# An encoder layer on one core: the first expert pair of the mixture takes up to 128 slots per expert in one pass

### What is the reference?

```python
a = rms_norm(h, g_ffn_norm)
g_val, g_idx = top_k(softmax(a @ w_group_router + b), 1)     # one of 4 groups
e_val, e_idx = top_k(softmax(el_of_that_group), 2)           # two of its 8 experts
gate = g_val * e_val / sum(e_val)
for e in range(32):
    hdn = silu(a @ w_gate[e]) * (a @ w_up[e])                # 1024 -> 256
    y = y + combine[:, e:e+1] * (hdn @ w_down[e])            # 256 -> 1024
out = h + y
```

### What was edited?

Pair 0 is taken out of `run_pairs` and gets a function `first_pair` of its own on each engine. Its main and its overflow set no longer hold slots 0 to 63 and 64 to 127 of both experts: the main set holds slots 0 to 127 of expert 0, the overflow set slots 0 to 127 of expert 16. Each gate, up and down product of this pair is then 128 columns wide and reads its expert's weights once. Further passes (`beyond`) run only from slot 128 on. The overflow set is always used for pair 0, so all counters start at 1, and pair 0's count subtracts 1 + 64.

For this the second block of the slot product is done with the first: `more_slots(4)` earlier, the first 32 columns of both blocks of tile 5 in `first_slots`, the other 96 of both in `last_slots`. VectorE writes the indices in six pieces instead of two and two. GpSimd gathers main, overflow, pair 1 and pair 2 rows in this order, all ahead of the slot-table writes. SyncE holds pair 2's up and down loads back until both of pair 0's gathers have landed (before: only its down loads, and one gather). The selection of tile 4's experts on VectorE goes ahead of the last residual add. In every pair GpSimd gathers the rows of pair j+3 ahead of the row writes of pair j, and the overflow writes are waited for ahead of the next use of their buffer instead of at once. `store_gates` of the last tile follows the first copies on ScalarE. Of the clock-keeping products, 8 + 40 become 16 + 8 + 8.

```diff
+        H_BANK = (3, 7)
@@ run_pairs
-            for j in range(4):
+            for j in range(1, 4):
@@ passes_counter
-            eng.reg_mov(before, 0)
+            eng.reg_mov(before, 1)
+            def beyond(again):
+                todo = eng.value_load(counts_i[0:1, 3, 0:1], min_val=0, max_val=PASSES - 2)
+                with eng.If(todo > 0):
+                    with eng.Fori(0, todo) as p:
+                        again(eng.snap(before))
+                        eng.reg_add(before, before, 1)
@@ sync
-            load_pair(sp, 2, 2, range(4))
+            load_pair(sp, 2, 2, range(2))
             sp.wait_ge(main.gathered[0], 16)
-            load_pair(sp, 2, 2, range(4, 6))
+            sp.wait_ge(over.gathered[0], 16)
+            load_pair(sp, 2, 2, range(2, 6))
             sp.wait_ge(more_mm, NT)
             sp.wait_ge(gates_stored, 16 * NT)
-            sp.wait_ge(idx_done, 13)
+            sp.wait_ge(idx_done, 16)
@@ tensor
+            def first_slots():
+                pe.wait_ge(slot_a_done, 2 * NT - 1)
+                pe.wait_ge(slot_b_done, 2 * NT - 1)
+                slot_product(NT - 1, 0, 0, slice(0, 1), False)
+                pe.wait_ge(slot_a_done, 2 * NT)
+                slot_product(NT - 1, 128, 1, slice(0, 1), False).then_inc(slot_mm, 1)
             def last_slots():
                 pe.wait_ge(slot_b_done, 2 * NT)
                 slot_product(NT - 1, 0, 0, slice(1, 4), True).then_inc(slot_mm, 1)
+                slot_product(NT - 1, 128, 1, slice(1, 4), True).then_inc(more_mm, 1)
@@
-            for i in range(1, last - 1):
+            for i in range(1, last):
                 more_slots(i)
             pe.wait_ge(h_done, 2 * NT)
-            keep_clock(8)
             ranks(last)
-            last_slots()
+            first_slots()
+            keep_clock(16)
             pe.wait_ge(pos_done, NT)
             pe.matmul(ps[:, 6, 128:128 + E], ones_bf, m_sum[:, 0, :], start=True, stop=True).then_inc(total_mm, 1)
-            pe.wait_ge(idx_done, 5)
-            more_slots(last - 1)
-            more_slots(last)
-            keep_clock(40)
-            pe.wait_ge(counts_done, 1)
+            keep_clock(8)
+            pe.wait_ge(idx_done, 6)
+            last_slots()
+            keep_clock(8)
@@
+            def first_pair():
+                wide = ((main, 0), (over, 1))
+                for g in range(2):
+                    for q, lane in wide:
+                        if g == 0:
+                            pe.wait_ge(q.x_act, 1)
+                            pe.wait_ge(q.x_dve, 1)
+                        pe.wait_ge(part_in[2 * g + lane], 16)
+                        for k in range(KD):
+                            mm = pe.matmul(ps[:, GU_BANK[q.o], g * FH:(g + 1) * FH], xT[:, q.o, k, :], w_gu(0, 0, lane, k, g),
+                                           start=(k == 0), stop=(k == KD - 1))
+                        mm.then_inc((q.g_mm, q.gu_mm)[g], 1)
+                gather_transposes(main, g_rows[:, 1, :], main.gathered[1], 1)
+                hidden_transposes(main, 0)
+                hidden_transposes(over, 0)
+                for q, lane in wide:
+                    pe.wait_ge(q.hT_done, 1)
+                    pe.wait_ge(part_in[4 + lane], 16)
+                    for half in range(2):
+                        for k in range(2):
+                            mm = pe.matmul(ps[:, Y_BANK[q.o] + half, :], hT[:, q.o, k, :], w_dn(0, lane, k, half),
+                                           start=(k == 0), stop=(k == 1))
+                    mm.then_inc(q.y_mm, 1)
...
+                beyond(again)
             gather_transposes(main, g_rows[:, 0, :], main.gathered[0], 1)
+            pe.wait_ge(counts_done, 1)
+            gather_transposes(over, more_rows, over.gathered[0], 1)
+            first_pair()
             run_pairs(pe, pair)
@@ scalar
-            store_gates(last)
             act.activation(warm[:, :], no_token, ACT.Silu)
...
             x_copy(main, 0)
+            x_copy(over, 0)
+            store_gates(last)
+            first_pair()
             run_pairs(act, pair)
@@ vector
+                if i == NT - 1:
+                    route_experts(i - 1)
                 residual(i, 1)
-                if i >= 1:
+                if 1 <= i < NT - 1:
                     route_experts(i - 1)
...
-            slot_tokens(0, idx_all)
+            slot_tokens(idx_all, lo, lo, 0, every)
+            slot_tokens(idx_all, hi, lo, 128, one)
+            slot_tokens(idx_more, lo, hi, PAIRS, one)
+            slot_tokens(idx_more, hi, hi, 128 + PAIRS, every)
+            slot_tokens(idx_all, hi, hi, PAIRS, others)
+            slot_tokens(idx_more, lo, lo, 128, others)
             route_weights(NT - 1)
             table_place(NT - 1)
...
+            dve.wait_ge(slot_mm, NT + 1)
+            dve.wait_ge(more_mm, NT)
...
+            x_copy(main, 0)
+            dve.wait_ge(idx_done, 12)
             gates(0, 0)
-            x_copy(main, 0)
+            x_copy(over, 0)
...
+            def first_pair():
+                hidden(main, 0, 0)
+                hidden(over, 0, 3)
+                gates(1, 1)
+                hT_copy(main, 0)
+                hT_copy(over, 0)
+                x_copy(main, 1)
+                y_rows(main, 0, 0, g_rows[:, 0, :], 0)
+                y_rows(over, 0, 3, more_rows, 3)
@@ gpsimd, pair
+                if not (isinstance(j, int) and j + 3 >= PAIRS):
+                    ready((main.y_dve, j + 1))
+                    gather_pair(j + 3, b, 2 * j + 2)
+                landed = (over.added, 32 * pool.snap(before))
...
                 else:
-                    ready(*waits)
+                    ready((idx_set, puts(j)), (main.y_dve, j + 1), (main.added, 32 * j), landed)
                     put_rows(main, b, b)
-                if not (isinstance(j, int) and j + 3 >= PAIRS):
-                    gather_pair(j + 3, b, 2 * j + 2)
...
+            def first_pair():
+                pool.tensor_copy(idx_put[:, 0:1, :], put_all[:, 0:1, :]).then_inc(idx_set, 1)
+                ready((main.y_dve, 1))
+                gather_pair(3, 0, 2)
+                put_rows(main, 0, 0)
+                more_add(0)
...
             gather(g_rows[:, 0, :], table, idx_all[:, 0:1], main.gathered[0])
+            pool.wait_ge(idx_done, 4)
+            gather(more_rows, table, idx_more[:, 0:1], over.gathered[0])
+            pool.wait_ge(idx_done, 6)
             gather(g_rows[:, 1, :], table, idx_all[:, 1:2], main.gathered[1])
             gate_row(NT - 1)
+            gather(g_rows[:, 2, :], table, idx_all[:, 2:3], main.gathered[2])
```

More of the change, by code:

```diff
@@ L326, in rest @@
                             eng.reg_add(before, before, 1)
-            return first, rest
+            return beyond, first, rest
         def is_first(i, c):
@@ L460, in _ @@
             more = sp.alloc_register("more_total")
-            sp.reg_mov(more, 0)
+            sp.reg_mov(more, 1)
             def load_last_down(j, b):
@@ L911, in down_halves @@
                     mm.then_inc(main.y_mm, 1)
-            first_pass, rest_passes = passes_counter(pe)
+            beyond, first_pass, rest_passes = passes_counter(pe)
             def pair(j, i, b, last):
@@ L944, in pair, with again @@
                 rest_passes(todo, closing, again)
+            def first_pair():
[21 more added lines that the diff above has]
+                    mm.then_inc(q.y_mm, 1)
+                def again(n):
+                    gather_transposes(over, more_rows, over.gathered[0], n + 1)
+                    gate_up(over, 0, n, 0)
+                    hidden_transposes(over, n)
+                    down(over, 0, n)
+                beyond(again)
             gather_transposes(main, g_rows[:, 0, :], main.gathered[0], 1)
+            pe.wait_ge(counts_done, 1)
+            gather_transposes(over, more_rows, over.gathered[0], 1)
+            first_pair()
             run_pairs(pe, pair)
@@ L1186, in pair, with again @@
                 rest_passes(todo, lambda n: None, opening)
+            def first_pair():
+                silu(main, 0, 0)
+                silu(over, 0, 3)
+                x_copy(main, 1)
+                def again(n):
+                    x_copy(over, n)
+                    silu(over, n, 3)
+                beyond(again)
             x_copy(main, 0)
+            x_copy(over, 0)
+            store_gates(last)
+            first_pair()
             run_pairs(act, pair)
@@ L1505, in _ @@
             dve.wait_ge(counts_done, 1)
[L1506 to L1522, removed]
-            put_rows(idx_more, more_all, put_more)
             def x_copy(q, n):
@@ L1729, in more_gather @@
             def more_gather(j, p):
+                ready((over.added, 32 * pool.snap(before)))
                 src = slot_table.rearrange("(l j a s) c -> l j a s c", l=2, j=PAIRS, a=PASSES)
@@ L1784, in pair @@
                 else:
-                    waits = [(idx_set, puts(j)), (main.y_dve, j + 1)]
```

(13 more changed lines are left out.)

105 lines of the change are left out of this document (68 added, 37 removed).

### Where does the old version spend its time?

One profiled execution on the slowest core, in us unless ns is written; L12 is line 12 of the kernel. 1 busy time (PEld: TensorE's weight loads), 2 busy tenths in 40 slices (PEclk: granted clock), 3 DMA queues, 4 the chain that ended last, 5 costly groups with the idle time before them and its releaser, 6 DMA issues.

```text
span 598.3 us, 9493 instructions
## 1 busy us (share of the span) xinstructions
PE 529.8 (89%) x3304; PEld 389.4 (65%) x3305; DVE 229.6 (38%) x620; ACT 161.9 (27%) x416; POOL 155.1 (26%) x246
## 2 busy tenths in 40 slices
PE   4899999999989999999985789968988996999974
PEld 4887987987657767878885545645564563566541
DVE  4753342351767755527775122221212221222221
ACT  6734334332534323225552111111111111111110
POOL 0132232221523300003542403222321222223312
PEclk9999999999999999999996899998999997999999
DMA  8731010012321210079759539999999999999994
GB/s 338 278 91 37 0 37 1 0 71 77 106 72 71 70 36 36 36 275 424 290 170 350 213 144 354 393 408 408 395 379 398 381 376 408 416 392 410 381 366 101
DMA packets 34867, 137.44 MB, mean 230 GB/s; under 512 B 12680, under 2 KB 13339, under 8 KB 22758
## 3 DMA queue, kind: packets, MB, share of 16 engines
q1 hardware_dynamic: 25024, 121.29, 51.6%
q0 software_dynamic: 8160, 12.62, 7.4%
q10 hardware_dynamic: 1622, 2.73, 1.2%
HBM read 130.21 MB, written 21.80 MB: 254 GB/s over the span
## 4 chain that ended last, share of the span: by engine, by line
PE 51%; DMA 39%; DVE 4%; issue 2%; ACT 2%; POOL 1%; SPq 0%; ACTq 0%; DVEq 0%; POOLq 0%
DMA expert_w<-in_w_up 19%; DMA expert_w<-in_w_down 13%; PE ps L518 8%; PE ps L519 8%; PE ps L523 8%; DMA expert_w<-in_w_gate 5%; PE ps L881 3%; PE ps L716 3%; PE ps L624 3%; PE ps L638 3%; DMA token_gates<-gate_rows 2%; PE ps L641 2%; PE ps L701 2%; PE ps L897 1%; PE ps L777 1%
## 5 line engine op out<-in xcount | busy, mean ns | idle before, releaser
L881 PE MATMUL ps<-expert_w,xT 128*64 128x256 f32 x1120 | 128.1, 386 | 10.8 <-issue 5.4
L881 PEld LDWEIGHTS ps<-expert_w,xT 128*64 128x64 f32 x1120 | 91.9, 140 | 49.6 <-issue 15.6
L897 PE MATMUL ps<-expert_w,hT 128*64 128x512 f32 x272 | 64.4, 614 | 18.4 <-DVE hT L1546 18.4
L1165 ACT ACTIVATE s_act<-ps,gate 128x256 f32<-128x256 f32 x18 | 8.5, 474 | 210.9 <-PE ps L881 198.1
L1539 DVE SCALAR_TENSOR_TENSOR hid<-s_act,gate,ps 128x256 f32<-128x256 f32 x18 | 11.9, 664 | 126.4 <-ACT s_act L1165 114.2
L897 PEld LDWEIGHTS ps<-expert_w,hT 128*64 128x64 f32 x272 | 22.2, 140 | 49.8 <-issue 44.0
L1715 POOL DMA_INDIRECT out<-y_sb,idx_put x17 | 17.3, 1021 | 115.1 <-issue 51.9
L518 PE MATMUL ps<-w_in_hi,aT_hi 128*128 128x384 f32 (+2 forms) x120 | 43.7, 369 | 0.0
L1557 DVE SCALAR_TENSOR_TENSOR y_sb<-g_rows,gate,ps 128x1024 f32<-128x1024 f32 x15 | 19.2, 1281 | 60.8 <-PE ps L897 52.9
L519 PE MATMUL ps<-w_in_lo,aT_hi 128*128 128x384 f32 (+2 forms) x120 | 40.8, 345 | 0.0
L1067 ACT ACTIVATE p_sb<-ps,a_stat 128x512 f32<-128x512 f32 (+1 forms) x24 | 14.8, 616 | 54.3 <-DVE a_stat L1343 53.9
(11 more groups left out here) (243 smaller groups left out, 969.2 us busy)
## 6 DMA issues: line engine op xcount, KB each, us to landing
expert_w<-in_w_up SPq DMA_DIRECT2D x32, 1024.0 KB
expert_w<-in_w_gate SPq DMA_DIRECT2D x30, 1024.0 KB
expert_w<-in_w_down SPq DMA_DIRECT2D x30, 1024.0 KB
w_in_raw<-in_w_in SPq DMA_DIRECT2D x8, 608.0 KB, 8.8
w_out_raw<-in_w_out SPq DMA_DIRECT2D x8, 512.0 KB, 3.8
token_rows<-h_sb ACTq DMA_DIRECT2D x5, 512.0 KB
x_sb<-in_x_prompt SPq DMA_DIRECT2D x4, 512.0 KB, 10.5
x_res<-in_x_prompt SPq DMA_DIRECT2D x4, 512.0 KB, 3.2
```

The source lines that it names most:

```text
L881: mm = pe.matmul(ps[r, GU_BANK[q.o], g * FH:(g + 1) * FH], xT[:, q.o, k, r], w_gu(j, b, lane, k, g), start=(k == 0), stop=(k == KD - 1))
L897: mm = pe.matmul(ps[r, Y_BANK[q.o] + half, :], hT[:, q.o, k, r], w_dn(b, lane, k, half), start=(k == 0), stop=(k == 1))
```

### How long did it take before?

| | |
|---|---|
| median of three runs | 600.2 us |
| profiled execution | 599.93 us |
| its span | 598.3 us |
| mean granted TensorE clock | 0.978 |
| TensorE busy | 529.8 us (89%) |
| VectorE, ScalarE, GpSimd busy | 229.6, 161.9, 155.1 us |
| moved by DMA | 137.44 MB, mean 230 GB/s |
| one kind of weights of a pair | 2 loads of 1024 KB |

### What happened to the run time?

Faster: a run takes 1.4% less time than it did.

Four timed runs of the changed kernel have a median of 594.27 us (591.59 to 596.62), beside them the kernel before 600.38 us. The medians are 6.1 us (1.0%) apart, where 7.8 was forecast; the ratio is put at 0.9863, with an interval of 0.982 to 0.9906, in which the quotient of the medians (0.990) lies too. The change is faster, by 1.0 to 1.4%. The profiled execution took 593.30 us with a span of 591.6, 6.7 shorter than before.

What follows compares the result with a forecast made beforehand. Expert weight loads were taken to bound the kernel from 360.99 us on, held back by pair 0; -9.0 for an earlier pair 3 down load and +1.2 for row writes gave -7.8, 592.4 us, range 589.0 to 597.5 (likeliest case 590.5 to 594).

Steps and rivals of the forecast that it cites:

- The sum: Whole kernel: 9.0 us gained up to pair 3's down load, 1.2 lost to row writes, -7.8 us in all.
- the 0.3% taken: Timed runs: a measurement was taken to tell a difference of 0.3%, 1.8 us, from nothing.
- The bound: From 360.99 to 581.67 us expert weight loads set the time; issuing them earlier ends the kernel earlier by as much.
- The way to pair 0: Routing, slot products, gathers and transposes ahead of pair 0: first wide product at 327.8 us against 329.79, 2.0 earlier.
- late-clock rival: Pair 0's transposes do not raise TensorE's clock, so its wide products start slow: -5.1 instead of -7.8 us; chance 25%.
- The wide pass: Pair 0's 32 gate and up products at 128 columns: 0.446 us each, 14.3 in all, ending at 342.1.
- dearer rival: Pair 0's 128-column products cost 0.51 us each: +2.1 for gate and up, +1.0 for down, 595.5 us; chance 10%.
- TensorE still sets the start, narrowly: Pair 3's down load: TensorE is done with pair 0 at 351.5 us, the queue ready at 350.5, 1.0 before.
- Row writes and stream: Pair 0's row writes, at about 352 us, fall into the full weight stream: 1.2 us lost (0 to 1.5).
- The step that failed: Pair 15, the end: TensorE has some 2 us to spare and the weights set the end, so nothing is lost.
- a sign of being wrong: Pair 15: TensorE ending last instead of the up weights was listed among what would show the forecast wrong.
- slower rival: Pair 0's overflow gather lands late; at 16 us after its start the kernel is 3.1 us slower, 603; chance 5%.

Runs made afterwards that it cites:

- halves run: The changed kernel with pair 0's gate and up products each cut into two 64-column products, timed against the kernel before the change: ratio 0.9878.
- second control: The changed kernel, unedited, profiled and timed again beside the kernel before the change: ratio 0.9866 (0.9821 to 0.9912).

### Why was the prediction right, and where it was off?

- **The sum.** In the two profiles it came out as -8.79 + 1.04 + 1.05 = -6.70, for -9.0 + 1.2 + 0 = -7.8: the median of 594.27 lies within the range. The measurement was blunter than the 0.3% taken (the interval is 0.4% on each side).
- **The bound** was read rightly: from 351.82 to pair 15 the chain is weight loads in both profiles. Pair 3's down load is 8.79 us earlier, pair 15's first down load 7.75.
- **The way to pair 0.** Forecast: 2.0 us earlier at the wide pass. Measured from tile 4's routing: 22.63 against 26.49, 3.9 earlier. Of the edits, the selection gave 1.6 (6.87 for 8.43) where 1.0 was taken; I had bounded it by the logits' end, which itself moved (6.84 us behind tile 4's routing for 7.68). The two-block slot product (1.92 for 2 x 1.08), the index pieces and the two 96-column products (2.00 for 2.28) were as costed or a little cheaper; with the transposes (3.02 from the first to the last, for 3.4) this made the way from tile 5's routing to the wide pass 2.3 shorter (15.76 for 18.06), where 1.0 was forecast.
- **The clock.** The late-clock rival is out: main transposes took 1.92 (half clock, forecast 2.2), the overflow ones 1.31, and the wide pass ran at full clock from its start (14.08; granted 1.00). Sixteen transposes in front of it did no harm; the clock rose while they ran (325.74 to 328.76):

```profile
326.00:328.00 2.00, 2.00 (x11) 1.88 (x10) 0.69 (x4) 0.31 (x2) 1.33 (x4) 0.50 0.61 229
328.00:330.00 2.00, 1.87 (x12) 1.57 (x11) 1.60 (x9) 1.93 (x8) 0.35 (x1) 1.00 0.88 225
```

  What it would have cost by the rule of the Trainium skill (TensorE: Matmul & The Clock Gate, Part 4: PE-mode transpose), that a transpose does not count as busy time for the clock, did not come. Whether the transposes or the products ahead of them raised the clock, no run here separates.
- **The wide pass.** 14.08 for 14.3, the down products 7.13 for 7.3, from first wide product to pair 3's down load 22.94 for 23.7. The dearer rival (0.51 a product) is out, and the halves run shows that nothing in its gate and up products was width.
- **Queue and TensorE level.** "TensorE still sets the start, narrowly" holds: 3.4 us less of it gains nothing, 3.4 us more costs 3.6. The margin of 1.0 is smaller than these runs resolve. Pair 3's up load already waited for the queue: it went out at 344.75, 1.8 us behind the end of the wide pass.
- **Row writes and stream.** +1.04 us for +1.2. The number fits; that row writes are its cause is not shown, as profiles of changed kernels scatter between 215.5 and 220.2.
- **The step that failed** is the one taken at nothing: the end. I gave TensorE "some 2 us to spare" and put the whole end on the weights. In the changed profile it costs 1.05, and TensorE instead of the up weights ends last in pair 15, which the prediction had named as a sign of being wrong. The stall before pair 15 is TensorE's own (the 1.84 stood as "issue" in the earlier trace rows, and I had read it as slack), so there was nothing to spare; and after it the clock was down for a part of the products, 8.81 us for 7.66 with the wait between them.
- **The arrival** at tile 4's routing, +2.95 in the profiled pair, was no term of the sum at all. With the 11.7 gained behind it, the forecast of 9.0 up to pair 3's down load (measured 8.79) came out near by luck: the local gain was under-sized by 2.7 and the arrival took it back, 1.6 of it by the half clock of this one profile.

The slower rival, a late overflow gather, did not come: it landed 4.7 us after its start (322.60 to 327.34, forecast 4.6). But it landed just as its transposes could begin (327.45), not 1.4 us ahead of them: with everything around it faster than costed, it had become the limit for both TensorE and the queue. In that rival the prediction also slips by 0.6 us: a landing after 16 us makes the queue ready at 320.4 + 16 + 25.5 = 361.9 and not 362.5, 2.5 us slower in all and not 3.1.

### What carries over to other kernels?

When a stage that waits on buffers is followed by one that streams bytes, look for the last issue behind which the queue never goes idle again, and ask how early that one goes out and whether the queue or the engine holds it. Test both sides, by lengthening and shortening each, since two level limits hide each other, and look for the event from which both count. Do not take an "issue" gap as slack before a run has tried to fill it. And before a difference ahead of the change is put down to the change or to nothing, look at the granted clock there in both profiles, and take a second profile of each kernel.

### What was not expected?

- A TensorE stall of 1.84 to 3.06 us (0.56 in one profile) between the last two pairs that clock-keeping products, which wait for nothing, do not fill (2.43 us with them in place).
- Two readings of one kernel at 0.9821 and 0.9885; executions of one changed kernel spread over 5 to 8 us (590.0 to 597.95 for the second control). The kernel before, 2 us wide in its first three runs, spreads as far when run more often (598.91 to 606.32 in fifteen runs).
- A stretch of half clock of 1.6 us in code that no edit touches, there or absent from one profile of a kernel to the next.
- A gate-row store of 16 KB holds ScalarE for 2.7 to 4.2 us in every profile, with or without the weight loads beside it thinned out.
